# A fifth slot for gathered expert rows, paid for by keeping half of the token rows and sums in DRAM

## The chip, the cores and the metric

The kernel runs on one core of a Trainium2 chip. The metric is the device time of one execution in microseconds (us); less is better. Time before: 4996.72 us, the median of 3 runs (4981.99 to 5007.55 us).

## What is computed

One layer of a hybrid decoder trunk for 1024 prompt tokens and 64 sample tokens: a mixer (gated delta net and Mamba-2), cross attention to a memory, and a PEER feed-forward with product keys, each with a residual; then a last norm. The change touches only the feed-forward:

```python
def peer_ffn(h, w_pq, sub_keys, peer_u, peer_v):
    # per token and head (8): scores against 2 x 128 sub-keys, top 16 of the 16 x 16 sums -> idx (16 of 128^2 experts)
    gate = softmax(best_s)
    act  = gelu(einsum('thkd,td->thk', peer_u[idx], t))
    return einsum('thk,thkd->td', gate * act, peer_v[idx])
```

All numbers are float32; a product is made as three matmuls of a high and a low part (`split_product`, lines 128 to 130).

## The kernel before, in words

**Two ways of doing the same sum.** The stage `experts` treats the 1088 tokens in two groups. 640 tokens are *dense*: TensorE multiplies them with all 16384 experts, whose gates are zero where an expert wasn't picked. The other 448 (three tiles of 128 tokens and a last one, whose 64 tokens are spread over 128 partitions) are *gathered*: for each pick, GpSimd (POOL) issues an indirect DMA that fetches, for each of 128 tokens, that token's own expert row, 2048 numbers of `peer_rows` (u and v side by side, 1 MB in all). VectorE (DVE) takes the dot product of the u half with the token's row (`dot`, line 3051; token rows lie in `xg`, called `f_rows`), ScalarE (ACT) makes the coefficient (gelu and gate, `coefficient`, lines 2965 to 2970), and DVE adds coefficient times the v half into a sum in PSUM (`accumulate`, line 3063). There are 3 x 128 + 64 = 448 picks.

**Slots.** A gathered row lies in one of `SLOTS` = 4 slots, in `space`, the memory of the residual, which waits in DRAM meanwhile. Gather n takes the slot of pick n - 4, so POOL waits until `accumulate(n - 4)` is done (line 2845).

**Turns.** Both run together in 32 turns, each with four rows of 128 experts and 14 picks, in an order written out by hand for each engine. In a turn TensorE makes the hidden products of rows 1, 2, 3 and of row 0 of the next turn (8 banks of 24 matmuls, ring of three PSUM banks), then the outputs (16 banks of 12 matmuls, o0 to o15, a ring of three other banks; bank o needs DVE's `add(o - 3)`, line 3045).

The text numbers things within a turn: dot 0 to 13, gather 0 to 13 and accumulate 0 to 13 are those of the turn's 14 picks; u0 to u3 and v0 to v3 are the turn's weight tiles. A weight tile is loaded by SyncE's queue (SP, line 2818), rounded by ACT (`high`, line 2949, the *copy*) and its rest is taken by POOL (`low`, line 2837, the *subtraction*). One in-order POOL queue holds both subtractions and gathers. In a turn it runs: v0, gather 2, v1, gather 3, u3, gather 4, v2, gather 5, u0 of the next turn, gather 6, v3, gathers 7 to 10, u1 of the next turn, gathers 11 and 12, u2 of the next turn, gather 13, and gathers 0 and 1 of the next turn.

DVE's order: in the first half of a turn, for each hidden bank the gating (line 3030) and the low half (line 3036), with dots 0 to 6 and accumulates between them; in the second half, `add(o)` and after it one dot or one accumulate: dot 7 after add 0, dot 8 after add 2, dot 9 after add 4, dot 10 after add 6, dot 11 after add 9, dot 12 after add 11, dot 13 after add 13. ACT's order has each coefficient right after the work that stands beside the dot; the copies of u1 and u2 of the next turn stand at outputs 1 and 7 (lines 3013 to 3016), behind the coefficients of dots 7 and 10.

```python
n = PER * turn + 2            # POOL, lines 2854 to 2876, cut
low("v", 0, turn); gather(n); low("v", 1, turn); gather(n + 1)
low("u", 3, turn); gather(n + 2); low("v", 2, turn); gather(n + 3)
low("u", 0, turn + 1); gather(n + 4); low("v", 3, turn)
for m in range(5, 9): gather(n + m)
low("u", 1, turn + 1); gather(n + 9); gather(n + 10)
low("u", 2, turn + 1)
for m in range(11, PER): gather(n + m)
```

**Before and after the turns.** `queries` ends with four transposes that TensorE makes of the gathered tokens and that ACT copies into `xg` (lines 2617 to 2621), while DVE still searches. After the last turn SP fetches the residual (line 2829), TensorE transposes the four sums (lines 2924 to 2930) that ACT left in `xg` in place of the token rows (`take_acc`), and DVE adds them (lines 3097 to 3100).

Of the kernel before, what the change touches and what calls it, by code (L numbers as in the profile page):

```python
# [15 lines left out]
F32 = mybir.dt.float32  # L16
# [30 lines left out]
DCHUNKS = [(0, 320), (320, 320)]  # L47
PICKS = PHEADS * TOPK
TAIL_PICKS = PICKS // 2
SLOTS = 4  # L50


class Phase(ExitStack):
# [2464 lines left out]
                make_onehots(LAST)  # L2518


def queries(nc, bank, banks, const, parts, w, h, norm, low_on_vector, keys_in, hs, fg, tail, xg, space):

# [10 lines left out]
    with Phase(nc) as ctx:  # L2533
# [3 lines left out]
        def signal(name, unit=1):  # L2537
            return Signal(nc, ctx, f"query_{name}", 1, unit)
# [27 lines left out]
        with nc.Block() as block:  # L2566
            @block.sync
            def _(sp):
                for n in range(OUTS_Q):
                    if n >= 2:  # L2570
                        sp.wait_ge(split[n % 2].sem, split[n % 2].at(n // 2))
                    sp.dma_start(wb[n % 2][:, :, :], w[n]).then_inc(loaded[n % 2].sem, 16)
                    if n == 1:
                        sp.dma_start(keys[:, :, :], keys_in).then_inc(keys_loaded.sem, 16)
                        for k in range(KT):
                            sp.dma_start(hs[k], h[:, k, :]).then_inc(spilled.sem, 16)
                sp.wait_ge(spilled.sem, spilled.at(KT))
# [170 lines left out]
    return space[:, end - 2 * TAIL_PICKS:end - TAIL_PICKS].bitcast(U32), space[:, end - TAIL_PICKS:end]  # L2748


def experts(nc, bank, banks, const, d, gd, fd, xg, idx, gate_of, space, hs, hd, hg):

# [24 lines left out]
    with Phase(nc) as ctx:  # L2777
# [11 lines left out]
        ends = SLOTS * 2 * D_MODEL  # L2789
# [18 lines left out]
        with nc.Block() as block:  # L2808
            @block.sync
            def _(sp):  # L2810
                def fetch(x, j, turn):
                    n = place(x, j, turn)
                    if n >= STAGES:
                        sp.wait_ge(lo_done.sem, lo_done.at(n - STAGES + 1))
                    src = d[f"peer_{x}"][GROUP * turn + j]
                    if x == "u":
                        src = src.rearrange("p k n -> p (k n)")
                    sp.dma_start(stage[:, n % STAGES, :], src).then_inc(loaded[n % STAGES].sem, 16)
                for j in range(FIRST):
# [12 lines left out]
            def _(pool):  # L2832
# [46 lines left out]
            def _(pe):  # L2879
# [41 lines left out]
                    body(TRIPLES, turn - 3 * TRIPLES, turn == TURNS - 1)  # L2921
                pe.wait_ge(acc_taken.sem, acc_taken.at(GT + 1))
                pe.wait_ge(added.sem, added.at(O * TURNS) + 3)
                for k in range(KT):
                    for g in range(GT):
                        nc.tensor.transpose(bank[k][:, P * g:P * g + P], xg[:, g, P * k:P * k + P], const["ident"][:, :])
                    for half in (0, BLOCK):
                        mm = nc.tensor.matmul(bank[k][:, GTOK:GTOK + BLOCK], xg[:, GT, P * k:P * k + P], const["ident"][:, half:half + BLOCK],
                                              start=(half == 0), stop=(half != 0))
                    mm.then_inc(acc_turned.sem, 1)  # L2930

            @block.scalar
            def _(act):
# [88 lines left out]
            def _(v):  # L3022
# [80 lines left out]
def trunk(nc, d, out):  # L3103

    with Phase(nc) as ctx:
# [51 lines left out]
        with Phase(nc) as part:  # L3157
            gd = nc.dram_tensor("expert_gates", (NKEYS // 2, P, DTOK // BLOCK, 2 * BLOCK), F32, kind="Internal").ap()
            hs = nc.dram_tensor("residual_kept", (KT, P, T), F32, kind="Internal").ap()
            fd = tuple(part.enter_context(nc.sbuf_tensor(f"f_dense_{x}", [P, KT, T - GTOK], F32R)) for x in ("hi", "lo"))  # L3160
            xg = part.enter_context(nc.sbuf_tensor("f_rows", [P, GT + 1, D_MODEL], F32))
            idx = part.enter_context(nc.sbuf_tensor("pick_index", [P, GT, PICKS], U32))
            gate_of = part.enter_context(nc.sbuf_tensor("pick_gate", [P, GT, PICKS], F32))
            with Phase(nc) as inner:
                fg = tuple(inner.enter_context(nc.sbuf_tensor(f"f_gather_{x}", [P, KT, GTOK], F32R)) for x in ("hi", "lo"))
                fn = tuple(Joined(*x) for x in zip(fg, fd))
                space = h[:, :, :].rearrange("p k n -> p (k n)")
                tail = tuple(x[:, :, DTOK:] for x in fd)
                queries(nc, bank, banks, const, fn, d["w_pq"], h, const["gains"][:, 3, :], (0, 3, 6), d["keysT"], hs, fg, tail, xg, space)
# [3 lines left out]
            experts(nc, bank, banks, const, d, gd, fd, xg, idx, gate_of, space, hs, hd, hg)  # L3173
# [101 lines left out]
```

## Time and profile before

| | |
|---|---|
| median of 3 runs | 4996.72 us (4981.99 to 5007.55) |
| the profiled execution | 4996.9 us, of which the span of its instructions is 4995.1 us |
| stage `experts` | from about 2910 us to 4957 us of the span |
| busy in the span | PE 4311.8 us (86%), DVE 3225.4 (65%), POOL 1906.3 (38%), ACT 1559.3 (31%) |
| DMA | 865 MB; the gathers' queue moves 469.79 MB of it |

The profile is one execution. Its page gives, per group of instructions, how often it ran, its busy time, its mean, and the idle time of its engine just before it with what ended it. "Idle" of an engine that is not waited for costs nothing, so the place of a wait in the order above counts more than its sum. Times of rows are us from the start of the span.

### The profile page before, as it was taken

Reading aid. Unit: us, or ns where it says so; the run is one execution under the profiler, and the core shown is the slowest. Engines: PE = TensorE matmul, PEld = TensorE weight load, DVE = VectorE, ACT = ScalarE, POOL = GpSimd, SP = SyncE. Lnnn points to the kernel's source line nnn. Section 1 sums busy time; section 2 is a strip of 40 time slices with the busy share of each in tenths; the row PEclk is TensorE's granted clock in tenths of the full one; section 3 lists DMA queues with packets and bytes.
Section 4 is the critical chain, followed back from the end, with each engine's and each line's share of the span. In section 5 each row is a group of like instructions: output and inputs, shape, how many; then the busy total and the mean of one; then the engine's idle time right before and its main releaser. Section 6 shows DMA issues by size and latency. Waiting matters only on the chain. (4 is left out here: it accounts for less than half of the span.)

```text
span 4995.1 us, 74942 instructions
## 1 busy us (share of the span) xinstructions
PE 4311.8 (86%) x28128; PEld 4100.3 (82%) x28128; DVE 3225.4 (65%) x6712; ACT 1559.3 (31%) x3110; POOL 1906.3 (38%) x1091
## 2 busy tenths in 40 slices
PE   7899999986887898789937879999999999999996
PEld 4888888886876898589936768999998999988896
DVE  3455555553666231236799958788778778778787
ACT  2333333332332221122205633333333333333332
POOL 0222222211221331022105656656555556655552
PEclk9899999997998999999978889999999999999998
DMA  3211111112321413311004488889888889888885
GB/s 144 61 41 40 40 40 40 40 28 59 81 81 41 172 34 132 112 67 51 22 2 134 135 302 318 313 326 331 315 320 317 319 318 332 324 317 324 316 328 208
DMA packets 297761, 865.25 MB, mean 173 GB/s; under 512 B 27118, under 2 KB 158622, under 8 KB 237214
## 3 DMA queue, kind: packets, MB, share of 16 engines
q0 software_dynamic: 64512, 469.79, 25.6%
q1 hardware_dynamic: 214558, 349.99, 21.8%
q10 hardware_dynamic: 18432, 41.95, 2.5%
q8 instruction: 170, 2.79, 0.2%
q14 instruction: 89, 0.73, 0.0%
HBM read 783.08 MB, written 78.58 MB: 172 GB/s over the span
## 5 line engine op out<-in xcount | busy, mean ns | idle before, releaser
L3051 DVE CUSTOM_DVE_ANT_0 residual<-residual,f_rows 128x1024 f32<-128x1024 f32 x448 | 675.8, 1509 | 190.0 <-DMA residual<-in_peer_rows,pick_index 163.8
L128 PE MATMUL psum_banks<-f_dense_hi,exp_u_hi 128*128 128x320 f32 x2048 | 649.9, 317 | 106.9 <-POOL exp_u_lo L2837 43.9
L128 PE MATMUL psum_banks<-exp_hidden_hi,exp_v_hi 128*128 128x320 f32 x2048 | 646.3, 316 | 72.9 <-DVE residual_dense L3045 60.5
L2846 POOL DMA_INDIRECT residual<-in_peer_rows,pick_index x384 | 486.7, 1268 | 497.7 <-DVE psum_banks L3063 441.6
L129 PE MATMUL psum_banks<-f_dense_lo,exp_u_hi 128*128 128x320 f32 x2048 | 641.3, 313 | 0.0
L130 PE MATMUL psum_banks<-f_dense_hi,exp_u_lo 128*128 128x320 f32 x2048 | 641.0, 313 | 0.0
L129 PE MATMUL psum_banks<-exp_hidden_lo,exp_v_hi 128*128 128x320 f32 x2048 | 640.4, 313 | 0.0
L130 PE MATMUL psum_banks<-exp_hidden_hi,exp_v_lo 128*128 128x320 f32 x2048 | 640.1, 313 | 0.0
L3063 DVE SCALAR_TENSOR_TENSOR psum_banks<-residual,psum_banks 128x1024 f32<-128x1024 f32 x444 | 567.7, 1279 | 0.0
L128 PEld LDWEIGHTS psum_banks<-f_dense_hi,exp_u_hi 128*128 128x128 f32 x2048 | 392.7, 192 | 125.2 <-DVE exp_hidden_lo L3036 54.0
L128 PEld LDWEIGHTS psum_banks<-exp_hidden_hi,exp_v_hi 128*128 128x128 f32 x2048 | 391.1, 191 | 86.8 <-DVE residual_dense L3045 71.5
L2968 ACT ACTIVATE residual<-residual 128x1 f32<-128x1 f32 x448 | 90.9, 203 | 1169.9 <-DVE residual L3051 1169.9
L129 PEld LDWEIGHTS psum_banks<-f_dense_lo,exp_u_hi 128*128 128x128 f32 x2048 | 393.0, 192 | 0.0
L130 PEld LDWEIGHTS psum_banks<-f_dense_hi,exp_u_lo 128*128 128x128 f32 x2048 | 392.2, 192 | 0.0
L130 PEld LDWEIGHTS psum_banks<-exp_hidden_hi,exp_v_lo 128*128 128x128 f32 x2048 | 391.4, 191 | 0.0
L129 PEld LDWEIGHTS psum_banks<-exp_hidden_lo,exp_v_hi 128*128 128x128 f32 x2048 | 391.3, 191 | 0.0
L2837 POOL TENSOR_TENSOR exp_v_lo<-exp_stage,exp_v_hi 128x1024 fp32r<-128x1024 f32 x128 | 316.9, 2476 | 180.8 <-ACT exp_v_hi L2949 179.2
L2837 POOL TENSOR_TENSOR exp_u_lo<-exp_stage,exp_u_hi 128x1024 fp32r<-128x1024 f32 x128 | 316.0, 2469 | 73.3 <-ACT exp_u_hi L2949 71.5
L128 PE MATMUL psum_banks<-x_normed_hi,dn_w_hi 128*128 128x384 f32 (+1 forms) x768 | 281.7, 367 | 23.0 <-POOL dn_w_lo L153 23.0
L153 POOL TENSOR_TENSOR dn_w_lo<-dn_w,dn_w_hi 128x1024 fp32r<-128x1024 f32 x32 | 91.3, 2853 | 532.6 <-ACT dn_w_hi L150 532.6
L3030 DVE TENSOR_TENSOR psum_banks<-psum_banks,exp_gates 128x320 f32<-128x320 f32 x256 | 126.9, 496 | 222.3 <-ACT psum_banks L2955 222.0
L2409 POOL TENSOR_TENSOR route_onehots<-route_onehots,route_picked_gates_t 128x512 f32<-128x512 f32 x160 | 166.4, 1040 | 260.4 <-DVE route_onehots L2503 247.0
(500 smaller groups left out, 10103.5 us busy)
## 6 DMA issues: line engine op xcount, KB each, us to landing
exp_stage<-in_peer_u SPq DMA_DIRECT2D x128, 512.0 KB, 6.3
exp_stage<-in_peer_v SPq DMA_DIRECT2D x128, 512.0 KB, 4.9
expert_gates<-route_gates SPq DMA_DIRECT2D x10, 4096.0 KB, 15.9
exp_gates<-expert_gates ACTq DMA_DIRECT2D x128, 320.0 KB, 5.2
dn_w<-in_w_dn SPq DMA_DIRECT2D x32, 512.0 KB, 3.6
ssd_w<-in_w_ssm SPq DMA_DIRECT2D x20, 512.0 KB, 5.0
ssd_row_decay<-gate_rows SPq DMA_DIRECT2D x16, 576.0 KB, 14.1
heads<-mixed_heads SPq DMA_DIRECT2D x16, 544.0 KB, 11.6
```

What stands on the lines that cost most here:

```text
L128: nc.tensor.matmul(out, w[0], x[0], start=start, stop=False)
L129: nc.tensor.matmul(out, w[0], x[1], start=False, stop=False)
L130: return nc.tensor.matmul(out, w[1], x[0], start=False, stop=stop)
L153: return self.nc.gpsimd.tensor_tensor(self.lo[:, place, :, :], self.raw[:, :, :], self.hi[:, place, :, :].bitcast(F32), ALU.subtract)
L2409: nc.gpsimd.tensor_tensor(E[w % RING][:, 1, :, :], E[w % RING][:, 1, :, :], gateT[:, at][:, :, None].to_broadcast([P, PICK, NK]), ALU.mult ...
L2837: nc.gpsimd.tensor_tensor(lo, stage[:, n % STAGES, :], hi.bitcast(F32), ALU.subtract).then_inc(lo_done.sem, 1)
L2846: nc.gpsimd.indirect_dma_start(slot[:, n % SLOTS, :, :].rearrange("p x n -> p (x n)"), None, d["peer_rows"], bass.IndirectOffsetOnAxis(ap= ...
L2968: nc.scalar.activation(gelus[:, r:r + 1], dots[:, r:r + 1], ACT.Gelu).then_inc(dot_gelu.sem, 1)
L3030: nc.vector.tensor_tensor(b, b, own, ALU.mult).then_inc(gated.sem, 1)
L3051: nc.vector.tensor_tensor_reduce(u, u, xg[:, g, :], 1.0, 0.0, ALU.mult, ALU.add, dots[:, r:r + 1]).then_inc(dotted.sem, 1)
L3063: op = nc.vector.scalar_tensor_tensor(acc, rows, coefs[:, r:r + 1], acc, ALU.mult, ALU.add)
```

## The change

`SLOTS` becomes 5, so gather n waits for `accumulate(n - 5)`. The fifth slot is a new tensor (`exp_slot`) of 8 KB per partition. It takes the room of half of `xg`, which now holds `TILES` = 2 tiles instead of 4:

- In `queries`, token rows of tiles 2 and 3 are copied into unused columns of `query_normed` and stored by SP to DRAM (`fr`); all four copies now begin after the last transpose.
- In `experts`, tile g uses place g % 2. The sum of tile 0 is stored to DRAM (`sums`) in turn 10 and the rows of tile 2 loaded over it in turn 11; the same for tiles 1 and 3 in turns 19 and 20. SP does it, behind the weight loads of that turn.
- After the last turn SP loads the two stored sums back, ahead of the residual, and TensorE waits for them.

```diff
-SLOTS = 4
+SLOTS = 5
+TILES = 2
...
# queries, SP and ACT
+                for r in range(TILES):
+                    sp.wait_ge(rows_taken.sem, rows_taken.at(r + 1))
+                    sp.dma_start(fr[r], later[r]).then_inc(rows_kept.sem, 16)
+                sp.wait_ge(rows_kept.sem, rows_kept.at(TILES))
...
-                for g in range(GT):
-                    act.wait_ge(turned.sem, turned.at(g + 1))
-                    nc.scalar.activation(xg[:, g, :], banks[:, 2 * g:2 * g + 2, :].rearrange("p b n -> p (b n)"), ACT.Copy)
-                act.wait_ge(turned.sem, turned.at(GT + 1))
-                nc.scalar.activation(xg[:, GT, :], banks[:, 2 * GT:2 * GT + 2, :].rearrange("p b n -> p (b n)"), ACT.Copy)
+                for g in (2, 3, 0, 1):
+                    act.wait_ge(turned.sem, turned.at(GT + 1))
+                    to = xg[:, g, :] if g < TILES else later[g - TILES]
+                    op = nc.scalar.activation(to, banks[:, 2 * g:2 * g + 2, :].rearrange("p b n -> p (b n)"), ACT.Copy)
+                    if g >= TILES:
+                        op.then_inc(rows_taken.sem, 1)
...
# experts, SP: in the turns, and after them
+                    for g in range(TILES):
+                        if turn == taken_in(g) + 1:
+                            sp.wait_ge(acc_taken.sem, acc_taken.at(g + 1))
+                            sp.dma_start(sums[g], xg[:, g, :]).then_inc(sums_kept.sem, 16)
+                        if turn == taken_in(g) + 2:
+                            sp.wait_ge(sums_kept.sem, sums_kept.at(g + 1))
+                            sp.dma_start(xg[:, g, :], fr[g]).then_inc(rows_loaded.sem, 16)
                 sp.wait_ge(axpy.sem, axpy.at(R))
+                for r in range(TILES):
+                    sp.dma_start(early[r], sums[r]).then_inc(sums_loaded.sem, 16)
...
# experts, POOL: the wait is the same line, n >= SLOTS: axpy.at(n - SLOTS + 1)
-                    nc.gpsimd.indirect_dma_start(slot[:, n % SLOTS, :, :].rearrange("p x n -> p (x n)"), None, d["peer_rows"],
+                    nc.gpsimd.indirect_dma_start(slot[n % SLOTS].rearrange("p x n -> p (x n)"), None, d["peer_rows"],
...
# experts, PE
+                pe.wait_ge(sums_loaded.sem, sums_loaded.at(TILES))
+                whole = [*early, *(xg[:, r, :] for r in range(TILES))]
...
# experts, DVE: dot
+                    if r == 0 and g >= TILES:
+                        v.wait_ge(rows_loaded.sem, rows_loaded.at(g - TILES + 1))
```

On POOL no instruction changes its place; only every fifth gather writes `exp_slot`, and the waits are for one accumulate earlier. From the middle of a turn (u0, gather 6, v3, gathers 7 to 10, u1, gathers 11 and 12, u2), before:

```order
L2837 TENSOR_TENSOR exp_u_lo<-exp_stage,exp_u_hi 128x1024
L2846 DMA residual<-in_peer_rows,pick_index 128x2048
L2837 TENSOR_TENSOR exp_v_lo<-exp_stage,exp_v_hi 128x1024
L2846 DMA residual<-in_peer_rows,pick_index 128x2048 x4
L2837 TENSOR_TENSOR exp_u_lo<-exp_stage,exp_u_hi 128x1024
L2846 DMA residual<-in_peer_rows,pick_index 128x2048 x2
L2837 TENSOR_TENSOR exp_u_lo<-exp_stage,exp_u_hi 128x1024
```

and now (`residual` is the space of the first four slots):

```order
L2862 TENSOR_TENSOR exp_u_lo<-exp_stage,exp_u_hi 128x1024
L2871 DMA residual<-in_peer_rows,pick_index 128x2048
L2862 TENSOR_TENSOR exp_v_lo<-exp_stage,exp_v_hi 128x1024
L2871 DMA residual<-in_peer_rows,pick_index 128x2048 x2
L2871 DMA exp_slot<-in_peer_rows,pick_index 128x2048
L2871 DMA residual<-in_peer_rows,pick_index 128x2048
L2862 TENSOR_TENSOR exp_u_lo<-exp_stage,exp_u_hi 128x1024
L2871 DMA residual<-in_peer_rows,pick_index 128x2048 x2
L2862 TENSOR_TENSOR exp_u_lo<-exp_stage,exp_u_hi 128x1024
```

Nothing moved past anything: the four gathers still stand between the subtractions of v3 and u1.

On SP's queue, the end of the stage, before:

```order
L2818 DMA exp_stage<-in_peer_u 128x1024
L2818 DMA exp_stage<-in_peer_v 128x1024 x2
L2829 DMA residual<-residual_kept 128x384 x8
L2808 UNCONDITIONAL_BRANCH
L268 UNCONDITIONAL_BRANCH
```

and now:

```order
L2834 DMA exp_stage<-in_peer_u 128x1024
L2834 DMA exp_stage<-in_peer_v 128x1024 x2
L2852 DMA residual<-gathered_sums_kept 128x1024 x2
L2854 DMA residual<-residual_kept 128x384 x8
L2824 UNCONDITIONAL_BRANCH
```

The two loads of sums stand ahead of the eight loads of the residual, which the final adds wait for.

## Rows read from the trace of the kernel before

**Rows 1.** Busy time by stage, turns 1 to 31: length, engines, PE clock, DMA share, GB/s.

```profile
2995.00:4930.00 1935.00, 1788.48 (x11748) 1757.81 (x11747) 1558.07 (x2276) 638.86 (x1604) 1145.60 (x676) 0.98 0.89 321
```

**Rows 2.** PE's waits in the same stretch: who waited for whom, total us, times, longest.

```profile
PE psum_banks L128 <- DVE residual_dense L3045: 58.3, 36, 2.5
PE psum_banks L128 <- DVE exp_hidden_lo L3036: 46.4, 36, 4.1
```

**Rows 3.** The dots as a group, same stretch: count | busy, mean ns | idle before.

```profile
L3051 DVE CUSTOM_DVE_ANT_0 residual<-residual,f_rows 128x1024 f32<-128x1024 f32 x431 | 649.1, 1506 | 182.2 <-DMA residual<-in_peer_rows,pick_index 155.9 <-DMA residual<-in_peer_rows,residual 25.2
```

**Rows 4.** POOL's waits, same stretch.

```profile
POOL residual L2846 <- DVE psum_banks L3063: 512.7, 236, 4.4
```

**Rows 5.** Timeline of turn 10's second half: start, us, instruction [idle before <-releaser].

```profile
3600.41 1.23 DVE L3051 CUSTOM_DVE_ANT_0 residual<-residual,f_rows 128x1024 f32<-128x1024 f32 x1
...
3602.11 1.04 ACT L2949 ACTIVATE exp_u_hi<-exp_stage 128x1024 fp32r<-128x1024 f32 x1
...
3603.51 0.94 POOL L2846 DMA_INDIRECT residual<-in_peer_rows,pick_index  x1 [2.39 <-DVE psum_banks L3063]
3603.60 1.23 DVE L3051 CUSTOM_DVE_ANT_0 residual<-residual,f_rows 128x1024 f32<-128x1024 f32 x1
...
3604.47 2.63 POOL L2837 TENSOR_TENSOR exp_u_lo<-exp_stage,exp_u_hi 128x1024 fp32r<-128x1024 f32 x1
...
3612.92 2.42 POOL L2837 TENSOR_TENSOR exp_u_lo<-exp_stage,exp_u_hi 128x1024 fp32r<-128x1024 f32 x1 [1.92 <-ACT exp_u_hi L2949]
...
3615.20 1.22 DVE L3051 CUSTOM_DVE_ANT_0 residual<-residual,f_rows 128x1024 f32<-128x1024 f32 x1 [1.49 <-DMA residual<-in_peer_rows,pick_index]
...
3615.48 1.76 POOL L2846 DMA_INDIRECT residual<-in_peer_rows,pick_index  x1
...
3624.02 1.23 DVE L3051 CUSTOM_DVE_ANT_0 residual<-residual,f_rows 128x1024 f32<-128x1024 f32 x1 [2.28 <-DMA residual<-in_peer_rows,pick_index]
```

**Rows 6.** Timeline of turn 13's second half: dot 7, u1, dot 8, output o6.

```profile
3789.37 1.23 DVE L3051 CUSTOM_DVE_ANT_0 residual<-residual,f_rows 128x1024 f32<-128x1024 f32 x1 [0.27 <-DMA residual<-in_peer_rows,pick_index]
...
3793.43 2.39 POOL L2837 TENSOR_TENSOR exp_u_lo<-exp_stage,exp_u_hi 128x1024 fp32r<-128x1024 f32 x1
...
3794.39 2.52 DVE L3051 CUSTOM_DVE_ANT_0 residual<-residual,f_rows 128x1024 f32<-128x1024 f32 x1 [1.79 <-DMA residual<-in_peer_rows,pick_index]
...
3797.38 0.41 PE L128 MATMUL psum_banks<-exp_hidden_hi,exp_v_hi 128*128 128x320 f32 x1 [2.54 <-DVE residual_dense L3045]
```

**Rows 7.** Timeline of turn 11's first half: v3's copy, gather 6, dot 4, v3's subtraction.

```profile
3648.19 1.04 ACT L2949 ACTIVATE exp_v_hi<-exp_stage 128x1024 fp32r<-128x1024 f32 x1
...
3650.25 0.95 POOL L2846 DMA_INDIRECT residual<-in_peer_rows,pick_index  x1 [3.97 <-DVE psum_banks L3063]
3650.29 1.22 DVE L3051 CUSTOM_DVE_ANT_0 residual<-residual,f_rows 128x1024 f32<-128x1024 f32 x1
...
3651.22 2.56 POOL L2837 TENSOR_TENSOR exp_v_lo<-exp_stage,exp_v_hi 128x1024 fp32r<-128x1024 f32 x1
```

**Rows 8.** Timeline of turn 7's first half: dot 4 and v3's subtraction.

```profile
3397.32 3.67 DVE L3051 CUSTOM_DVE_ANT_0 residual<-residual,f_rows 128x1024 f32<-128x1024 f32 x1 [0.68 <-DMA residual<-in_peer_rows,pick_index]
...
3397.49 2.41 POOL L2837 TENSOR_TENSOR exp_v_lo<-exp_stage,exp_v_hi 128x1024 fp32r<-128x1024 f32 x1
```

**Rows 9.** Timeline after the last turn: residual loads, first transposes, first final add.

```profile
4945.27 3.65 SPq L2829 DMA_DIRECT2D residual<-residual_kept  x8
...
4946.36 0.55 PE L2926 MATMUL psum_banks<-const_ident,f_rows 128*128 128x128 f32 x3 [2.84 <-ACT f_rows L2974]
...
4952.48 0.55 DVE L3099 TENSOR_TENSOR residual<-residual,psum_banks 128x384 f32<-128x384 f32 x1 [7.23 <-DMA residual<-residual_kept]
```

**Rows 10.** DMA issues: KB of one, median us from issue to landing.

```profile
exp_stage<-in_peer_v SPq DMA_DIRECT2D x128, 512.0 KB, 4.9
```

**Rows 11.** Timeline of the end of `queries`: ACT's last copy, DVE's last search instruction.

```profile
2502.42 1.02 ACT L2621 ACTIVATE f_rows<-psum_banks 128x1024 f32<-128x1024 f32 x1 [2.67 <-PE psum_banks L2692]
...
2512.59 0.29 DVE L2718 FIND_INDEX8 residual<-residual,query_normed 128x8 uint32<-128x128 f32 x1
```

More of the change, by code:

```diff
@@ L2518, in _, with queries @@
                 make_onehots(LAST)
-def queries(nc, bank, banks, const, parts, w, h, norm, low_on_vector, keys_in, hs, fg, tail, xg, space):
+def queries(nc, bank, banks, const, parts, w, h, norm, low_on_vector, keys_in, hs, fg, tail, xg, fr, space):
     OUTS_Q, LOW = 2 * PHEADS, -3.0e38
@@ L2548, in queries @@
         s2 = flat[:, 2 * TP:3 * TP].rearrange("p (t k) -> p t k", k=NKEYS)
+        later = [flat[:, D_MODEL * (4 + r):D_MODEL * (5 + r)] for r in range(TILES)]
         loaded = [signal(f"w_loaded{r}", 16) for r in range(2)]
@@ L2748, in tail_picks, with experts @@
     return space[:, end - 2 * TAIL_PICKS:end - TAIL_PICKS].bitcast(U32), space[:, end - TAIL_PICKS:end]
-def experts(nc, bank, banks, const, d, gd, fd, xg, idx, gate_of, space, hs, hd, hg):
+def experts(nc, bank, banks, const, d, gd, fd, xg, fr, sums, idx, gate_of, space, hs, hd, hg):
     GROUP, STAGES, TABLES = 4, 3, 3
@@ L2782, in signal @@
             return Signal(nc, ctx, f"exp_{name}", per, unit)
-        slot = space[:, 0:SLOTS * 2 * D_MODEL].rearrange("p (s x n) -> p s x n", s=SLOTS, x=2)
+        own = SLOTS - 1
+        inside = space[:, 0:own * 2 * D_MODEL].rearrange("p (s x n) -> p s x n", s=own, x=2)
+        slot = [*(inside[:, n, :, :] for n in range(own)), sb("slot", [P, 2, D_MODEL])[:, :, :]]
+        early = [space[:, D_MODEL * (4 + r):D_MODEL * (5 + r)] for r in range(TILES)]
         stage = sb("stage", [P, STAGES, D_MODEL])
@@ L2788, in experts @@
         G = sb("gates", [P, TABLES, 2 * DCHUNKS[0][1]])
-        ends = SLOTS * 2 * D_MODEL
+        ends = own * 2 * D_MODEL
         dots, gelus, coefs = (space[:, ends + PICKS * n:ends + PICKS * n + PICKS] for n in range(3))
@@ L2800, in experts, with taken_in @@
         acc_taken, acc_turned = signal("acc_taken"), signal("acc_turned")
+        sums_kept, sums_loaded, rows_loaded = (signal(x, 1, 16) for x in ("sums_kept", "sums_loaded", "f_rows_loaded"))
+        def taken_in(g):
+            return (2 * PICKS * (g + 1) + 1) // OPS
         def gates_of(q):
@@ L2923, in _ @@
                 pe.wait_ge(added.sem, added.at(O * TURNS) + 3)
+                pe.wait_ge(sums_loaded.sem, sums_loaded.at(TILES))
+                whole = [*early, *(xg[:, r, :] for r in range(TILES))]
                 for k in range(KT):
                     for g in range(GT):
-                        nc.tensor.transpose(bank[k][:, P * g:P * g + P], xg[:, g, P * k:P * k + P], const["ident"][:, :])
+                        nc.tensor.transpose(bank[k][:, P * g:P * g + P], whole[g][:, P * k:P * k + P], const["ident"][:, :])
                     for half in (0, BLOCK):
-                        mm = nc.tensor.matmul(bank[k][:, GTOK:GTOK + BLOCK], xg[:, GT, P * k:P * k + P], const["ident"][:, half:half + BLOCK],
+                        mm = nc.tensor.matmul(bank[k][:, GTOK:GTOK + BLOCK], whole[GT][:, P * k:P * k + P], const["ident"][:, half:half + BLOCK],
                                               start=(half == 0), stop=(half != 0))
@@ L2973, in take_acc @@
                     act.wait_ge(axpy.sem, axpy.at(min(PICKS * (g + 1), R)))
-                    nc.scalar.activation(xg[:, g, :], acc, ACT.Copy).then_inc(acc_taken.sem, 1)
+                    nc.scalar.activation(xg[:, g % TILES, :], acc, ACT.Copy).then_inc(acc_taken.sem, 1)
                 def gather_step(e):
@@ L3049, in dot @@
                     v.wait_ge(gathered[n % SLOTS].sem, gathered[n % SLOTS].at(n // SLOTS + 1))
-                    u = slot[:, n % SLOTS, 0, :]
-                    nc.vector.tensor_tensor_reduce(u, u, xg[:, g, :], 1.0, 0.0, ALU.mult, ALU.add, dots[:, r:r + 1]).then_inc(dotted.sem, 1)
+                    if r == 0 and g >= TILES:
+                        v.wait_ge(rows_loaded.sem, rows_loaded.at(g - TILES + 1))
+                    u = slot[n % SLOTS][:, 0, :]
+                    nc.vector.tensor_tensor_reduce(u, u, xg[:, g % TILES, :], 1.0, 0.0, ALU.mult, ALU.add, dots[:, r:r + 1]).then_inc(dotted.sem, 1)
                 def accumulate(n):
@@ L3055, in accumulate @@
                     v.wait_ge(coef_ready.sem, coef_ready.at(n + 1))
-                    rows = slot[:, n % SLOTS, 1, :]
+                    rows = slot[n % SLOTS][:, 1, :]
                     if r == 0:
@@ L3168, in trunk @@
                 tail = tuple(x[:, :, DTOK:] for x in fd)
-                queries(nc, bank, banks, const, fn, d["w_pq"], h, const["gains"][:, 3, :], (0, 3, 6), d["keysT"], hs, fg, tail, xg, space)
+                queries(nc, bank, banks, const, fn, d["w_pq"], h, const["gains"][:, 3, :], (0, 3, 6), d["keysT"], hs, fg, tail, xg, fr, space)
             route(nc, bank, const, d, gd, idx, gate_of, space)
@@ L3172, in trunk @@
             hg = space[:, 0:KT * GTOK].rearrange("p (k n) -> p k n", n=GTOK)
-            experts(nc, bank, banks, const, d, gd, fd, xg, idx, gate_of, space, hs, hd, hg)
+            experts(nc, bank, banks, const, d, gd, fd, xg, fr, sums, idx, gate_of, space, hs, hd, hg)
             y = part.enter_context(nc.sbuf_tensor("y_out", [P, KT, T], F32))
```

5 lines of the change are left out of this document (4 added, 1 removed).

## The prediction

> **What bounds the kernel now.** I read the busy time by stage first. From 2995 to 4930 us, 30 of the 32 turns, PE is busy for 1788 of 1935 us at a granted clock of 0.98; DVE has 1558, POOL 1146, and the DMA engines a share of 0.89 [rows 1]. So PE is nearly full, and only its idle 147 us can be won. The view of waits says who makes it idle: DVE's adds for 58.3 us and DVE's low halves for 46.4 us [rows 2]. DVE isn't full, but late: it stands idle for 181 us before dots whose rows haven't landed (155.9 + 25.2), and a dot takes 1506 ns in the mean [rows 3] where an undisturbed one takes 1.23 us [rows 5]. POOL, who issues the gathers, waits 512.7 us for slots, 236 times [rows 4]. Read by sums alone, a slot is what is missing.
>
> The timeline shows where in a turn these waits lie, and that is what decides. Dot 13 waits 2.28 us, but its gather, at 3615.48, waited for no slot: it stands in POOL's queue behind the subtraction of u2, and that waited 1.92 us for ACT's copy [rows 5]. The copy stands behind the coefficient of dot 10, so a slot more moves nothing here. Counted over the 32 turns, 31 of the 144 waits for rows stand before dot 13 like this one, 24 before dot 11 and 47 before dots 2 and 3 (gathers behind v0 and v1): 155 of all 189 us. In those places POOL hardly ever waits for a slot. Only 18 waits, 13.9 us, stand before dots 7 to 9, whose gathers are held by slots; the 1.79 us of turn 13 is one [rows 6].
>
> **What the slot does instead.** A slot more lets POOL run ahead between v3 and u2, up to 4 us. That moves two subtractions against two dots.
>
> *Subtraction u1 and dot 8.* In turn 10 ACT's copy of u1 ends at 3602.11 + 1.04 = 3603.15; POOL reaches the subtraction at 3604.47 only, since gather 10 waited 2.39 us for accumulate 6. Dot 8 starts at 3603.60 and is through at 3604.83 [rows 5]: the late subtraction runs in the gap behind it. 28 of the 31 turns that have a u1 look like this one, to 0.1 us. With five slots gather 10 needs accumulate 5 and is issued some 3 us earlier, so the subtraction starts right behind the copy, as u2's does: at 3603.2. It takes 2.42 us like u2's [rows 5], until 3605.6, over the start of dot 8. What a dot does then stands in turn 13: the subtraction ran from 3793.43 to 3795.82; dot 8 began at 3794.39 and took 2.52 us, to 3796.91, 1.09 us after the subtraction [rows 6]. The dot waits for all of the subtraction. So dot 8 ends at 3606.7 instead of 3604.8: 1.9 us late.
>
> What this costs PE: in turn 13 dot 8 ended 7.54 us after dot 7's start, in turn 10 4.42 [rows 5, 6]; it was 3.1 us late, and PE waited 2.54 us at output 6 [rows 6]. So 0.6 us of lateness are free. 1.9 - 0.6 = 1.3 us per turn is the lower bound; the upper is 1.7, where the whole lateness (less 0.2 for a touch of dot 9 that goes) is handed on through dots 10 and 13 to the next turn. 28 turns: 36 to 48 us. I take 1.5, **+42 us**, between the two because dot 13 ends about when PE's outputs do, so DVE's chain counts in some turns and PE's in the others.
>
> *Subtraction v3 and dot 4.* In nine turns gather 6 waits about 4 us for a slot, as in turn 11; v3's subtraction then follows at 3651.22, behind the start of dot 4 at 3650.29. The copy was done at 3648.19 + 1.04 = 3649.23 [rows 7]; starting there, the subtraction ends at 3651.7 and the dot at 3652.8 instead of 3651.5: 1.3 us. In seven more turns gather 6 waits 0.6 us, and the subtraction would move from 0.9 to about 0.4 us behind the dot's start. The nearest row is turn 7, where a dot that began 0.17 us ahead of the subtraction took 3.67 us, 2.4 too long [rows 8]. Upper bound 9 x 1.3 + 7 x 2.4 = 29 us; lower bound 0, where PE is the later one in that half. I take **+10**, nearer to 0 since the 0.4 us lies nearer to the harmless 0.9 than to 0.17 and PE waits for low halves only 36 times [rows 2].
>
> Here a rule of the Trainium skill can be weighed. "SBUF — State Buffer", section "Who interferes with whom", says that a DVE instruction with two SBUF inputs contends with a GpSimd instruction that reads SBUF, and that whoever issues first holds the pair for the whole instruction. Turn 13 agrees. Turn 7 does not, by its recorded starts: the dot started first and lost 2.4 us all the same. By the rule the seven turns would cost nothing, and the upper bound would be 12 us.
>
> *Waits that a slot does hold.* The 13.9 us before dots 7 to 9 go, and in three turns a 3 us wait of gather 5. Bounds 0 and -17 us; **-9**, half of it, since much of a dot's wait passes without a wait of PE.
>
> *Dot 11.* Its gather comes 1.3 us earlier, and its wait of 1.49 us could go; but the subtraction of u2 ends at 3612.92 + 2.42 = 3615.34, so a dot that starts earlier waits for that instead of starting at 3615.20 [rows 5]. Nothing.
>
> *Transfers in the turns.* Two stores and two loads of 512 KB on SP, which have turns of slack before dots 256 and 384 want them: 2.1 MB at 321 GB/s are 6.5 us of DMA time, in engines that are free for 11% of it [rows 1]. Nothing; 6.5 us if that room is gone. SP's waits there are for sums taken a turn before, so no weight load queues behind them.
>
> *End of `queries`.* The four copies of 1.02 us start when the last one did, at 2502.42, and end at 2506.5; the stores start by 2504.5 and land 4.9 us later [rows 10, 11]. DVE searches until 2512.9 [rows 11] and covers it; without that cover it is 4 us.
>
> *After the last turn.* The sums' loads are issued first, at 4945.3 and 0.46 us later (8 take 3.65), and land 4.9 us after that, so PE starts at about 4950.6 instead of 4946.36, 4.3 us later; the residual's loads slip by two issues, 0.9 us, and the final adds wait for them until 4952.48 [rows 9, 10]. Bounds 0.9 and 4.3; **+2**, since the adds start on the loads and meet PE only at the end.
>
> Sum: 42 + 10 - 9 + 2 = +45 us. The profiled execution took 4996.9 us, the median of the runs is 4996.72, so the two agree: 4996.9 + 45 = **5042 us**. By the bounds: 36 + 0 - 17 + 1 = +20 to 48 + 29 + 0 + 4 = +81 us, 5017 to 5078.
>
> **The rivals.** *The rows land sooner (faster).* u1 ahead of its time pulls gathers 11 and 12 forward, so gather 13 finds less in front of it. Gather 13 landed after 3624.02 - 3615.48 = 8.5 us [rows 5]. If landing got short enough for all late dots, the idle of PE that DVE causes would go, except for the roughly 51 us at output 3, which stand in nearly every turn, late rows or not: 58.3 + 46.4 - 51 = 54 us [rows 2]. It decides from about 2 us less per landing. Against it: gathers 2 and 3 keep their place, and u1 still costs at least 36. 36 - 54 - 9 + 2 = -25 us: 4972 us. The Trainium skill, "DMA: Bandwidth & Descriptors", section "Anatomy of one DMA — SWDGE (gpsimd) path", fits such a DMA as 2.0 us + bytes/436e3, an estimate of 4.4 us for 1 MB alone, where this row shows 8.5. If the landing came near that, this rival would be the case. 12%.
>
> *The collision doesn't bite (no change).* The subtractions fall elsewhere, for instance because ACT's copy of u1 slips behind dot 8, and only the slot's waits go: -9 + 2 = -7, 4990 us; or the gain from sooner landings pays most of the 45, up to 5020. For it: DVE still has a fifth of its time free [rows 1]. Against: the copy follows dot 7 by the same 2.74 us in all turns. 16%.
>
> *It doesn't do what it says.* SP's spills or the waits for reloaded tiles stop the turns. Each wait has turns of slack, so 2 x 6 us at most: 5010 us. 2%, within the second rival's range.
>
> **How the numbers follow.** Forecast 70%, rivals 12, 16 and 2. A measurement of this kernel can tell 0.5%, 25 us, from no change. Slower by more, over 5022: nearly all of the forecast, a bit of which falls below, and worse sums of all bounds: 0.70. Between 4972 and 5022: 0.18. Faster: 0.12. The range holds the forecast's bounds and the second rival down to 4990, and goes up to 5088 in case the DMA engines, busy for 0.89 already [rows 1], land the 31 rows before dot 13 later by 0.3 us each, 10 us: 4990 to 5088. The likeliest case alone is 5017 to 5078.
>
> **What would show it.** In the changed profile POOL's wait for slots falls from 512.7 to under 250 us; u1's subtraction starts 0.1 us behind its copy; dot 8 takes about 3.1 us in most turns and the dots' mean rises above 1.55 us; PE waits for adds well over 58 us, with a new place, output 6. Waits before dots 2, 3 and 13 stay. I'm wrong if dot 8 stays at 1.23 us, if the landing of gather 13 falls under 7 us, or if the late dot 8 is caught up before output 6.

## The result, and the profile after

The changed kernel takes 5047.95 us (median of 4 runs, 5036.04 to 5058.22) where the kernel before took 4991.87 in the same series (4981.99 to 5007.55): ratio 1.0109, 95% interval 1.0069 to 1.0148, so it is slower by 34 to 74 us. The forecast was 5042 us. The two profiled executions lie 39.2 us apart (5036.04 and 4996.9): the turns are 47.8 us longer (from the start of dot 7 in turn 0 to dot 7 in turn 31: 4954.34 - 2957.20 = 1997.1 us, before 4918.48 - 2969.18 = 1949.3), the end is 2.6 us longer, and the stages ahead of the first dot were 11 us shorter in this execution (2923.91 for 2934.7).

The changed kernel from 2995 to 4930 us, as in [rows 1 to 4]: first the windows view (length, PE, PEld, DVE, ACT, POOL, PE clock, DMA share, GB/s), then PE's waits, the dots (residual is the four old slots, exp_slot the fifth) and POOL's waits.

```profile
2995.00:4930.00 1935.00, 1764.45 (x11494) 1727.25 (x11494) 1630.53 (x2218) 621.30 (x1559) 1176.26 (x659) 0.97 0.85 315
```
```profile
PE psum_banks L129 <- DVE residual_dense L3072: 80.5, 49, 2.3
PE psum_banks L129 <- DVE exp_hidden_lo L3063: 59.3, 42, 4.2
```
```profile
L3080 DVE CUSTOM_DVE_ANT_0 residual<-residual,f_rows 128x1024 f32<-128x1024 f32 x336 | 598.8, 1782 | 107.5 <-DMA residual<-in_peer_rows,pick_index 97.4 <-DMA residual<-in_peer_rows,residual 9.9
...
L3080 DVE CUSTOM_DVE_ANT_0 exp_slot<-exp_slot,f_rows 128x1024 f32<-128x1024 f32 x84 | 156.7, 1865 | 29.0 <-DMA exp_slot<-in_peer_rows,pick_index 22.6 <-DMA exp_slot<-in_peer_rows,residual 6.5
```
```profile
POOL exp_v_lo L2862 <- ACT exp_v_hi L2976: 239.4, 50, 7.6
POOL exp_u_lo L2862 <- ACT exp_u_hi L2976: 215.3, 67, 5.2
POOL residual L2871 <- DVE psum_banks L3092: 178.1, 87, 4.1
POOL exp_slot L2871 <- DVE psum_banks L3092: 55.4, 23, 4.5
```

The slot does what it is for: POOL waits 234 us for slots (178.1 + 55.4), not 512.7 [rows 4], and DVE 136 us for rows, not 181 [rows 3]. Yet DVE is busy 72 us longer with fewer instructions [rows 1], since a dot takes (598.8 + 156.7) / 420 = 1.80 us and not 1.51; and PE waits for adds 80.5 us instead of 58.3 [rows 2]. Where, the timeline of turn 9 shows (rows of ACT, POOL, DVE and PE in order of time; "..." stands for rows left out):

```profile
3520.64 1.04 ACT L2976 ACTIVATE exp_v_hi<-exp_stage 128x1024 fp32r<-128x1024 f32 x1
...
3522.24 0.95 POOL L2871 DMA_INDIRECT residual<-in_peer_rows,pick_index  x1 [0.15 <-issue]
...
3522.73 3.99 DVE L3080 CUSTOM_DVE_ANT_0 residual<-residual,f_rows 128x1024 f32<-128x1024 f32 x1
3523.20 2.44 POOL L2862 TENSOR_TENSOR exp_v_lo<-exp_stage,exp_v_hi 128x1024 fp32r<-128x1024 f32 x1
...
3537.67 0.41 PE L129 MATMUL psum_banks<-exp_hidden_hi,exp_v_hi 128*128 128x320 f32 x1 [2.26 <-DVE residual_dense L3072]
...
3539.23 1.05 ACT L2976 ACTIVATE exp_u_hi<-exp_stage 128x1024 fp32r<-128x1024 f32 x1
...
3540.36 2.41 POOL L2862 TENSOR_TENSOR exp_u_lo<-exp_stage,exp_u_hi 128x1024 fp32r<-128x1024 f32 x1 [1.92 <-ACT exp_u_hi L2976]
3540.67 3.17 DVE L3080 CUSTOM_DVE_ANT_0 exp_slot<-exp_slot,f_rows 128x1024 f32<-128x1024 f32 x1
...
3544.31 0.41 PE L129 MATMUL psum_banks<-exp_hidden_hi,exp_v_hi 128*128 128x320 f32 x1 [1.09 <-DVE residual_dense L3072]
```

Gather 6 is issued 0.49 us before dot 4 starts, and v3's subtraction follows right behind. Dot 4 takes 3.99 us under it, and PE waits 2.26 us at output 3; u1's subtraction starts 0.08 us behind its copy, dot 8 takes 3.17 us under it, and PE waits 1.09 us at output 6. Summed over all turns' rows: dot 8 takes 3.1 to 3.2 us in all 31 turns (before: 1.2 in 28), dot 4 over 1.8 us in 24 (before 10).

### The profile page after: what moved, and what is told of

Same layout as the page of the kernel before. It is cut to its first block and busy times, and to the rows that moved or that the text cites. A ratio compares the mean times of both kernels' runs of the same rounds, so it can differ in the third digit from the quotient of the medians.

```text
span 5034.1 us, 74953 instructions
## 1 busy us (share of the span) xinstructions
PE 4328.3 (86%) x28128; PEld 4108.7 (82%) x28128; DVE 3345.2 (66%) x6712; ACT 1558.7 (31%) x3110; POOL 1969.1 (39%) x1091
## 5 line engine op out<-in xcount | busy, mean ns | idle before, releaser
L3080 DVE CUSTOM_DVE_ANT_0 residual<-residual,f_rows 128x1024 f32<-128x1024 f32 x359 | 638.1, 1777 | 114.6 <-DMA residual<-in_peer_rows,pick_index 103.8
L2871 POOL DMA_INDIRECT residual<-in_peer_rows,pick_index x308 | 429.3, 1394 | 230.4 <-DVE psum_banks L3092 156.9
L3092 DVE SCALAR_TENSOR_TENSOR psum_banks<-residual,psum_banks 128x1024 f32<-128x1024 f32 x356 | 454.7, 1277 | 0.0
L129 PE MATMUL psum_banks<-x_normed_hi,dn_w_hi 128*128 128x384 f32 (+1 forms) x768 | 279.4, 364 | 21.9 <-POOL dn_w_lo L154 21.9
```

The lines of the kernel that those rows point to most:

```text
L129: nc.tensor.matmul(out, w[0], x[0], start=start, stop=False)
L2871: nc.gpsimd.indirect_dma_start(slot[n % SLOTS].rearrange("p x n -> p (x n)"), None, d["peer_rows"], bass.IndirectOffsetOnAxis(ap=(idx[:, g ...
L3080: nc.vector.tensor_tensor_reduce(u, u, xg[:, g % TILES, :], 1.0, 0.0, ALU.mult, ALU.add, dots[:, r:r + 1]).then_inc(dotted.sem, 1)
L3092: op = nc.vector.scalar_tensor_tensor(acc, rows, coefs[:, r:r + 1], acc, ALU.mult, ALU.add)
```

## The experiments

All times are ratios to the kernel before on the same chip, with 95% intervals. Of PE's waits by output and of dots by their place I give sums over the turns' rows.

**The spills alone (e1).** The gather's wait becomes `axpy.at(n - 4 + 1)`; all else is the change.

> The changed kernel with everything but the running ahead: five slots stand in the ring and the sums and token rows go by way of DRAM, but a gather waits for the accumulate four before it, as in the kernel before. Theory (u1's subtraction falls on dot 8): nothing of that is left, so only the longer end stays, 2.6 us in the changed kernel's profile: ratio to the kernel before 1.000 to 1.003, about 4994 us; dot 8 takes 1.23 us in 28 of 31 turns again. Rival (the spills, reloads and the longer end are the price): the loss stays, ratio 1.008 to 1.013, about 5045 us.

1.0015 (1.000 to 1.003); dot 8 at 1.2 us in 28 turns again. The ring, the spills and the longer end together cost 0 to 15 us; the rest of the loss comes with the running ahead.

**Holding the subtractions, too weakly (e2, e3).** `+ pool.wait_ge(axpy.sem, axpy.at(min(PER * turn + 7, R)))` ahead of `low("u", 1, turn + 1)`; in e3 also `axpy.at(min(PER * turn + 3, R))` ahead of `low("v", 3, turn)`.

> Five slots used in full, but POOL waits for accumulate 6 of the turn before it takes u1's subtraction, where the kernel before had that wait on gather 10. Theory: dot 8 is back at 1.23 us and the 42 us go; what is left is +10 for v3, -9 for the slot's waits, +3 for the end: ratio 0.998 to 1.004, about 4996 us. Rival 1 (five gathers in flight crowd each other in the DMA engines): the loss stays, ratio 1.006 to 1.013. Rival 2 (the late dot 8 is a bystander, since PE is bound elsewhere): same, ratio 1.006 to 1.013, with dot 8 at 1.23 us.

> As the run that holds u1, and POOL also waits for accumulate 2 before v3's subtraction, as gather 6 did in the kernel before. Theory: the +10 of v3 go too, and -9 + 3 stay: ratio 0.996 to 1.002, about 4986 us, 5 to 15 us under the run that holds u1 alone; dot 4 takes over 1.8 us in some 10 turns, not 24. Rival (v3 costs nothing, PE being the later one there): within 3 us of the run that holds u1 alone.

1.0095 (1.0073 to 1.0117) and 1.0114 (1.0089 to 1.0140): nothing came back. No rival is shown by that, since the edits held nothing: dot 8 took 3.2 us in 31 turns of both, dot 4 over 1.8 us in 28 and 27. In e2's timeline:

```profile
3620.21 1.05 ACT L2977 ACTIVATE exp_u_hi<-exp_stage 128x1024 fp32r<-128x1024 f32 x1
...
3621.43 2.40 POOL L2862 TENSOR_TENSOR exp_u_lo<-exp_stage,exp_u_hi 128x1024 fp32r<-128x1024 f32 x1 [2.03 <-DVE psum_banks L3093]
3621.65 3.26 DVE L3081 CUSTOM_DVE_ANT_0 residual<-residual,f_rows 128x1024 f32<-128x1024 f32 x1
```

By that wait the subtraction starts 0.17 us behind the end of the copy, still ahead of dot 8. What kept u1 off dot 8 in the kernel before was not that wait but the 0.94 us in which POOL issued gather 10 behind it [rows 5].

**The collision without the slot (e4).** The kernel before with `low("u", 1, turn + 1)` moved ahead of gather 10.

> The kernel before, four slots and nothing in DRAM, with one line of POOL's order moved: u1's subtraction stands ahead of gather 10 instead of behind it, so that it no longer waits for accumulate 6. Theory: it falls on dot 8 as in the changed kernel, which then takes about 3.1 us in 25 turns or more: +36 to +48 us, ratio 1.007 to 1.011, about 5034 us. Rival (the loss belongs to the fifth slot or the spills): ratio 0.998 to 1.003.

1.0206 (1.0180 to 1.0231), 103 us: more than either said. Dot 8 takes 2.3 to 3.2 us in all 31 turns, 3.1 or more in 25, as the theory has it, but the expectation left out what the move does to gather 10:

```profile
3579.36 2.41 POOL L2837 TENSOR_TENSOR exp_u_lo<-exp_stage,exp_u_hi 128x1024 fp32r<-128x1024 f32 x1 [1.92 <-ACT exp_u_hi L2950]
3579.68 3.17 DVE L3052 CUSTOM_DVE_ANT_0 residual<-residual,f_rows 128x1024 f32<-128x1024 f32 x1
3581.92 1.76 POOL L2846 DMA_INDIRECT residual<-in_peer_rows,pick_index  x1 [0.15 <-issue]
...
3589.91 1.23 DVE L3052 CUSTOM_DVE_ANT_0 residual<-residual,f_rows 128x1024 f32<-128x1024 f32 x1 [1.92 <-DMA residual<-in_peer_rows,pick_index]
...
3593.45 2.77 DVE L3052 CUSTOM_DVE_ANT_0 residual<-residual,f_rows 128x1024 f32<-128x1024 f32 x1
```

It is issued behind the subtraction, dot 10 waits for it in 31 turns (60 us in all), and dot 11 then falls under u2's subtraction (48 us). So the collision comes without a fifth slot too; how much of the 103 us it costs, this run can't tell.

**Holding them behind the dots (e5, e10, e6).** Five slots; e5: `+ pool.wait_ge(dotted.sem, dotted.at(PER * turn + 9))` ahead of u1; e10: `dotted.at(PER * turn + 5)` ahead of v3; e6: both.

> Five slots in full; POOL takes u1's subtraction only when dot 8 of the turn is through (the wait for accumulate 6 ended 0.17 us behind the copy, so that run held nothing: dot 8 still took 3.2 us in 31 turns). Theory: dot 8 is back at 1.23 us and most of the loss goes: ratio to the kernel before 1.000 to 1.005, about 5012 us where the kernel before has 5000. Rival (more gathers in flight, or DVE being the late one elsewhere): dot 8 at 1.23 us and the ratio still 1.007 to 1.012.

> The changed kernel with v3's subtraction behind dot 4 and u1's left free. Theory (the two collisions add up): the changed kernel's 1.0109 less 35 us, which holding v3 gave beside a held u1: ratio 1.002 to 1.006, about 5020 us; dot 8 still takes 3.2 us. Rival (DVE has room for one collision and pays for the second only): holding either one gives back nearly everything, ratio 0.997 to 1.001.

> As the run with u1 behind dot 8, and v3's subtraction behind dot 4 in the same way. Theory: dot 4 takes over 1.8 us in 10 turns or fewer (24 in the changed kernel) and 5 to 15 us go beyond that run: ratio 0.997 to 1.003. Rival (v3's collision is free, PE being the later one there): within 4 us of that run, or slower, where v3 then comes late for PE's outputs.

1.0035 (1.0019 to 1.0052), 1.0014 (0.9999 to 1.0028) and 0.9960 (0.9944 to 0.9976). The dots came out as the theories have them (dot 8 at 1.2 us in e5 and e6, still 3.1 to 3.2 in 30 turns of e10; dot 4 at most 1.4 us in e10 and e6), and so did e5's time. e10's lies between its theory (from 1.002) and its rival (to 1.001), and e6 gained 37 us beyond e5 where 5 to 15 were expected. Holding u1 gives back 37 us beside a free v3 (changed kernel less e5; +- 21, both intervals taken together) and 27 beside a held one (e10 less e6; +- 11); holding v3 gives back 47 (+- 21) and 37 (+- 12). Within these intervals the two add up, and e10's rival is out, since e6 is clearly faster than e10. The figures are net of what the waits themselves delay: before dot 13, DVE waits 60 us for rows in e5 and 61 in e6, 55 in the changed kernel. In e5 u1 starts when dot 8 is through:

```profile
3595.12 1.04 ACT L2977 ACTIVATE exp_u_hi<-exp_stage 128x1024 fp32r<-128x1024 f32 x1
...
3596.56 1.21 DVE L3081 CUSTOM_DVE_ANT_0 residual<-residual,f_rows 128x1024 f32<-128x1024 f32 x1
...
3597.87 2.41 POOL L2862 TENSOR_TENSOR exp_u_lo<-exp_stage,exp_u_hi 128x1024 fp32r<-128x1024 f32 x1 [3.54 <-DVE residual L3081]
...
3599.70 1.66 DVE L3081 CUSTOM_DVE_ANT_0 exp_slot<-exp_slot,f_rows 128x1024 f32<-128x1024 f32 x1
3600.42 1.76 POOL L2871 DMA_INDIRECT residual<-in_peer_rows,pick_index  x1
```

What PE waits for tells the two apart, by place and with the matmuls' own time (waits and matmuls are sums over all 12,288 matmuls of the stage, of one profiled execution each; the turns' length of a kernel as fast as the one before, e1, came out 12 us longer than its, so differences under that say little):

| | turns, us | PE's waits | matmuls | at output 3 | at output 6 |
|---|---|---|---|---|---|
| before | 1949.3 | 152.7 | 1873.0 | 51.2 | 7.4 |
| after | 1997.1 | 184.8 | 1887.8 | 61.1 | 21.9 |
| e5, u1 held | 1969.1 | 159.0 | 1886.9 | 62.7 | 0 |
| e10, v3 held | 1963.0 | 160.6 | 1878.5 | 38.9 | 28.9 |
| e6, both held | 1935.7 | 141.2 | 1870.8 | 42.3 | 0 |
| e12, below | 1811.1 | 50.6 | 1832.6 | 14.3 | 0 |

Output 6 is dot 8's bill: held, it is gone. Holding v3 takes 20 to 22 us off output 3. But a free dot 4 alone doesn't keep output 3 low: in e7 and e8, below, where v3 stays held and PE waits less elsewhere, 53 and 50 us stand there.

**The same two waits with four slots (e9).** e6's two waits put into the kernel before.

> The kernel before, with four slots and nothing in DRAM, and only the two waits of POOL added: u1's subtraction behind dot 8, v3's behind dot 4. Theory 1 (the fifth slot's own waits are worth little; what the run with both held gained over the kernel before came from the 10 collisions of dot 4 that were there already): ratio 0.994 to 0.998, the same as with five slots (0.996), dot 4 at 1.23 us in all turns. Theory 2 (the slot itself is worth its waits before dots 7 to 9, 9 to 20 us): ratio 0.998 to 1.003, behind the run with five slots by 9 us or more.

0.9989 (0.9970 to 1.0008). Holding the collisions that the kernel before had already gives back 5 us (-4 to 15), net of what the waits delay (67 us before dot 13, without them 54). Against e6 the slot with its spills and longer end is worth 0.29 +- 0.25%, 14 us (2 to 27): theory 2, at the edge of what these runs tell.

**Does POOL's order hold the late rows? (e7, e8, e12, e11)** e7 is e6 with gather 13 ahead of u2's subtraction, and that behind dot 11 (`dotted.at(PER * turn + 12)`). e8 also has gathers 2 and 3 ahead of v0 and v1. e12 also has gathers 4, 5, 6 ahead of u3, v2, u0:

```diff
+gather(n + 2)
 low("u", 3, turn)
-gather(n + 2)
+gather(n + 3)
 low("v", 2, turn)
-gather(n + 3)
+gather(n + 4)
 if not last: low("u", 0, turn + 1)
-gather(n + 4)
```

> As the run with u1 and v3 behind their dots, and gather 13 is issued ahead of u2's subtraction, which waits until dot 11 is through. Theory (the waits before dot 13 stand in POOL's queue, not at the slots): the 31 waits before dot 13, 55 us, fall under 10 us, dot 11 takes 1.23 us, and PE waits less at the last outputs and the first hidden rows: 20 to 55 us faster than that run, ratio 0.987 to 0.998. Rival (PE is the later one at the turn's end): DVE's waits go and the time stays within 10 us.

> As the run with gather 13 ahead, and gathers 2 and 3 are issued ahead of the subtractions of v0 and v1. Theory: the 49 waits before dots 2 and 3, 70 us, fall under 15 us, and 5 to 35 us go beyond that run, ratio 0.980 to 0.997. Rival 1: PE is the later one in the first half and the time stays. Rival 2: with dots 2 and 3 no longer late they fall on the subtractions of v0, v1 and u3 instead, and the stretched dots take back what the waits give.

> As the run with gathers 2 and 3 ahead (0.982), and gathers 4, 5 and 6 each issued one subtraction earlier. Theory: the waits before dots 5 and 6, 69 us, mostly go: 0 to 25 us faster, ratio 0.977 to 0.983. Rival: u3's, v2's and u0's subtractions come late for PE, or fall on dots 1 to 4, ratio 0.983 to 0.990.

0.9859 (0.9836 to 0.9883), 0.9824 (0.9800 to 0.9849) and 0.9723 (0.9701 to 0.9745). In e7 the waits before dot 13 are gone (60.8 us in e6, 0.0), and 50 us come, as the theory has it. In e8 those before dots 2 and 3 go too, but dots 5 and 6 now wait 69 us (26 in e7), and dot 0 is stretched by 24 us in all (2 in e7): the gain, 17 us, is at the edge of the intervals. e12 removes the waits before dots 5 and 6, and 50 us come, twice the upper end of what was expected. From 2995 to 4760 us of e12 (windows, PE's waits, dots):

```profile
2995.00:4760.00 1765.00, 1716.94 (x11549) 1701.24 (x11548) 1480.79 (x2230) 627.77 (x1573) 1180.64 (x662) 1.00 0.91 346
```
```profile
PE psum_banks L129 <- DVE residual_dense L3076: 15.7, 17, 1.7
PE psum_banks L129 <- DVE exp_hidden_lo L3067: 13.7, 7, 2.9
```
```profile
L3084 DVE CUSTOM_DVE_ANT_0 residual<-residual,f_rows 128x1024 f32<-128x1024 f32 x338 | 480.4, 1421 | 38.1 <-DMA residual<-in_peer_rows,pick_index 33.5 <-DMA residual<-in_peer_rows,residual 4.3
...
L3084 DVE CUSTOM_DVE_ANT_0 exp_slot<-exp_slot,f_rows 128x1024 f32<-128x1024 f32 x84 | 115.8, 1378 | 8.4 <-DMA exp_slot<-in_peer_rows,pick_index 7.0 <-DMA exp_slot<-in_peer_rows,residual 1.4
```

e12 beats both kernels: 4861.05 us, where the kernel before has 5004.33 on that chip.

e11 is e7's order with four slots and nothing in DRAM.

> Four slots and nothing in DRAM, with POOL's order of the run that issues gather 13 ahead of u2 (0.986 with five slots): u1, v3 and u2 behind dots 8, 4 and 11. Theory 1 (the order is what gains, the slot little): ratio 0.984 to 0.990. Theory 2 (the slot is what lets gather 13 go ahead: with four it needs accumulate 9 and not 8, and comes some 3 us later): ratio 0.990 to 0.996, with waits before dot 13 left.

0.9864 (0.9838 to 0.9890): theory 1. e7's gain is the order's; a slot more adds nothing to it that these runs can tell. Whether e12's order works with four slots wasn't tried.

## Why the prediction was right, and where its sum was not

The direction and the time came out as forecast, by the mechanism named, and every sign listed appeared: slot waits under 250 us, u1 0.1 us behind its copy, dot 8 at 3.1 us, output 6 as a place of waits (20 of 31 turns, before 3), unchanged waits before dots 2, 3 and 13 (25, 45 and 55 us; before 23, 44 and 54). But the sum was partly right by luck: terms that were off cancel.

- *u1 and dot 8*, +42 (36 to 48): 27 to 37 by the middles, of which only the 27 is clear of 42. The size of the delay was right, its price wasn't paid in every turn. In 11 turns PE doesn't wait at output 6; in just these the trace has a stretch of slow matmuls around output 3 (3.4 us), so PE is late itself and meets the add. Turn 14, windows ahead of it, in it and behind it:

```profile
3854.50:3858.00 3.50, 3.50 (x24) 3.24 (x23) 2.58 (x4) 0.82 (x3) 1.67 (x1) 1.00 0.85 318
3861.20:3864.60 3.40, 3.40 (x15) 3.40 (x14) 3.40 (x4) 1.17 (x2) 2.15 (x1) 0.51 0.93 345
3865.00:3868.50 3.50, 3.50 (x26) 3.50 (x25) 3.50 (x6) 0.50 (x2) 2.45 (x2) 1.00 0.68 171
```

  PE had waited 1.76 us at output 3, until 3859.77; then the granted clock was 0.51, its lower level of 1.2 GHz, and 15 matmuls passed where 24 to 26 do at 2.4.
- *v3 and dot 4*, +10 (0 to 29): this is the step that failed. Holding v3 gives back 37 to 47 us, of which 5 were paid before: some 32 to 42. That is clear of 10; against the upper bound of 29 the intervals leave it open. DVE's share is in the rows: dot 4's stretch grew from 23 to 47 us over the turns. The step took a 0.4 us lag of the subtraction as "nearer to the harmless 0.9 than to 0.17". It isn't harmless: in eight turns v3's subtraction now starts 0.43 to 0.62 us behind dot 4, and the dot loses 2.7 to 2.9 us in each, as in turn 9 above. Nor is that lag what decides, as turn 4 of the changed kernel shows (dot 3 with u0's subtraction, gather 6, dot 4 with v3's):

```profile
3195.07 1.21 DVE L3080 CUSTOM_DVE_ANT_0 exp_slot<-exp_slot,f_rows 128x1024 f32<-128x1024 f32 x1
3195.09 3.43 POOL L2862 TENSOR_TENSOR exp_u_lo<-exp_stage,exp_u_hi 128x1024 fp32r<-128x1024 f32 x1 [1.13 <-ACT exp_u_hi L2976]
...
3198.68 0.95 POOL L2871 DMA_INDIRECT residual<-in_peer_rows,pick_index  x1 [0.16 <-issue]
...
3199.20 3.96 DVE L3080 CUSTOM_DVE_ANT_0 residual<-residual,f_rows 128x1024 f32<-128x1024 f32 x1
3199.66 2.41 POOL L2862 TENSOR_TENSOR exp_v_lo<-exp_stage,exp_v_hi 128x1024 fp32r<-128x1024 f32 x1
```

  Dot 3 starts 0.02 us ahead of a subtraction and loses nothing; there the subtraction is the one that waits, 3.43 us long. Dot 4 starts 0.46 us ahead of one and loses 2.7 us: a gather's issue stands right ahead of that subtraction, and it began 0.52 us before the dot. Over both kernels' rows 126 dots start up to 1.1 us ahead of a subtraction. The 28 of them that lost over 2 us are just those with a gather's issue right ahead of the subtraction (0.25 us or less between them) that began 0.32 us or more before the dot; in the other 98 the issue began later (0.27 us before the dot at most) or there was none. That fits the prediction's two rows: in turn 11, the harmless one, gather 6 was issued 0.04 us before dot 4 [rows 7], in turn 7 0.80 us before it [rows 8]:

```profile
3396.52 0.95 POOL L2846 DMA_INDIRECT residual<-in_peer_rows,pick_index  x1 [0.62 <-DVE psum_banks L3063]
```

  A slot more brings gather 6 forward, and v3 right behind it. In e10 gather 6 is issued 0.50 to 0.77 us ahead of dot 4 in 12 turns, v3 waits, and dot 4 takes at most 1.4 us: the issue alone doesn't stretch it. That it takes an issue right ahead of the subtraction is read from the rows; no run kept v3 there and moved the issue. And "PE is the later one in that half" was wrong as well: the 51 us at output 3 do not stand there "late rows or not"; with the rows in time (e12) they are 14, in 15 turns. The prediction held turn 7 against the rule of the Trainium skill ("SBUF — State Buffer", "Who interferes with whom": whoever issues first holds the pair). The rows don't contradict the rule if POOL's work is counted from the issue: in all 28 cases that had begun before the dot, and where POOL had issued nothing right ahead, a lead of 0.02 us was enough for the dot.
- *The slot's waits*, -9 (0 to -17), *and the end*, +2: together -7; measured -14 (-27 to -2; e6 less e9), an interval that holds the forecast. The spills in the turns and the reload cost 0 to 15 us with the end (e1). The end alone:

```profile
4980.07 1.28 DVE L3092 SCALAR_TENSOR_TENSOR psum_banks<-residual,psum_banks 128x1024 f32<-128x1024 f32 x1
...
4981.38 0.80 SPq L2852 DMA_DIRECT2D residual<-gathered_sums_kept  x2
...
4986.40 0.66 PE L2953 MATMUL psum_banks<-const_ident,residual 128*128 128x128 f32 x2 [6.77 <-DMA residual<-gathered_sums_kept]
...
4991.22 0.56 DVE L3128 TENSOR_TENSOR residual<-residual,psum_banks 128x384 f32<-128x384 f32 x1 [9.87 <-DMA residual<-residual_kept]
```

  The final adds start 9.87 us after the last accumulate, 7.23 before [rows 9]: +2.6, between the bounds 0.9 and 4.3.
- *Dot 11, nothing*: its wait for rows (34 us) became a wait for u2's subtraction (stretched by 48 us), as said; it ends 6.3 us after dot 10's start in the mean, before 6.5. *End of `queries`, nothing*: ACT's copies end at 2494.7, and DVE still searches at 2508.
- Middles of what was measured: u1 32, v3 37 (less the 5 paid before), slot and end -14, sum 55, as the ratio has it. That they meet is no proof: the runs form one path from before to after. u1 was set 10 too high, v3 27 too low, slot and end 7 too high: 27 - 10 - 7 = 10, which the forecast's +45 lacks to 55. Of the three only v3's is clear of the intervals in both of its measurements.
- *Rows land sooner*: no. From issue to dot 13 it took 8.0 us in the mean (before 8.2).

## What to carry to other kernels

A wait that looks like lost time may be what keeps two engines out of each other's way: before adding a buffer, list what runs ahead once the wait is gone, and on what it then falls; place such work by a wait on the work it must not meet. If the late operand's request stands behind other work in its engine's queue, a buffer doesn't help and an order can: here e11 gains 1.4% with four slots, where the slot alone lost 1.1%.

## What the hardware showed beyond that

A dot and a subtraction that meet wait for each other whole. A dot that loses ends 1.07 to 1.10 us after the subtraction, whatever its start; a subtraction that loses ends 2.20 to 2.28 us after the dot, in all 98 cases counted above. A dot waits for two subtractions in a row, too: in e8, dot 0 from 3587.50 took 4.21 us through v0's and v1's (3585.85, both).

```profile
3585.85 4.77 POOL L2862 TENSOR_TENSOR exp_v_lo<-exp_stage,exp_v_hi 128x1024 fp32r<-128x1024 f32 x2
...
3587.50 4.21 DVE L3084 CUSTOM_DVE_ANT_0 exp_slot<-exp_slot,f_rows 128x1024 f32<-128x1024 f32 x1
```

A gather's issue by itself doesn't stretch a dot: in the fourteen traces 1,431 dots start while an issue is under way, with no subtraction near, and take 1.21 to 1.25 us. An issue that begins 0.1 to 0.9 us behind a dot's start is stretched, and ends 0.80 to 0.83 us after the dot (288 cases): in e5's rows above it takes 1.76 us and not 0.94. The 1.66 us of the dot in those rows are u1's subtraction again, which ends 1.08 us before the dot does.

From the kernel before to e12 PE's waits fall by 102 us, and the same 12,288 matmuls take 40 us less. At the lower clock the kernel before has 23 stretches, 95 us in all, and e12 has 8, 27 us; half of the difference is 34 us, most of the 40. That the waits bring these stretches about isn't shown: e5 waits 6 us longer than the kernel before and has 32 of them, 133 us.
